# Both attention phases of a two-layer decoder trunk with the calls of TensorE, VectorE and ScalarE put in another order

## The edit

The loops over slots are written in another order for all three engines in both layers; the calls and what they compute stay. Scores go about half a slot to a slot ahead (`scores(4c+2)` at the end of slot 3 in place of the start of the next slot, `scores(4c+3)` and `scores(4c)` likewise). In L = 1 `turn_sample` goes behind `half_unit(3c+1, 0)`; in both layers a page and a `scores` come between it and `turn_new`. `sample_values` parts 1 to 3, `turn_weights` and `turned_out` are placed anew beside pages. On ScalarE and VectorE the calls follow; the L = 1 `turned_out` of the second head is folded into the first. `page_copied` is written as a count over a table of pages by engine, and gives the same engine for each page as before; `weighted_values` in L = 1 waits for one page copy more, as one more page is turned ahead of it.

TensorE's order and the waits, the whole of that part:

```diff
+DVE_PAGES = [(1, 3, 5, 7, 9, 11, 13, 15), (0, 4, 8, 12)]
+
 def page_copied(L, n):

-    if L == 0:
-        return ("kt_dve" if n % 2 else "kt_act"), n // 2 + 1
-    if n % 4 == 0:
-        return "kt_dve", NB * PG // 2 + n // 4 + 1
-    return "kt_act", NB * PG // 2 + 3 * (n // 4) + n % 4
+    on_dve = [i % 16 in DVE_PAGES[l] for l in range(2) for i in range(NB * PG)]
+    t = NB * PG * L + n
+    return ("kt_dve" if on_dve[t] else "kt_act"), sum(d == on_dve[t] for d in on_dve[:t + 1])
+
+def group_copied(L, grp):
+
+    last = {}
+    for n in range(4 * grp, 4 * grp + 4):
+        name, count = page_copied(L, n)
+        last[name] = count
+    return sorted(last.items())

 def first_slot(j):

@@ -747,9 +755,8 @@
         def turned_out(m):
             act.wait_ge(S["w_turned"], NTASK * L + m + 1)
             A(pt_blocks(m, 0), turned_blocks(m, 0), ACT.Copy).then_inc(S["pt_act"], 1)
-
-        def turned_out_second(m):
-            A(pt_blocks(m, 1), turned_blocks(m, 1), ACT.Copy).then_inc(S["pt_second"], 1)
+            if L == 1:
+                A(pt_blocks(m, 1), turned_blocks(m, 1), ACT.Copy).then_inc(S["pt_second"], 1)

         def values_out(c):
...
         def weighted_values(c):
             pe.wait_ge(S["pt_act"], NTASK * L + TT * (c + 1))
             pe.wait_ge(S["pt_second"], NTASK * L + TT * (c + 1))
-            name, count = page_copied(L, min(16 * c + 26, NB * PG - 2) if L == 0 else min(16 * c + 27, NB * PG - 1))
+            name, count = page_copied(L, min(16 * c + 26, NB * PG - 2) if L == 0 else min(16 * c + 28, NB * PG - 1))
             pe.wait_ge(S[name], count)
...
         def page_scores(grp):
             p, o, s = grp // 4, grp % 4 // 2, grp % 2
-            for n in ((4 * grp + 2, 4 * grp + 3) if L == 0 else (4 * grp, 4 * grp + 3)):
-                name, count = page_copied(L, n)
+            for name, count in group_copied(L, grp):
                 pe.wait_ge(S[name], count)
...
@@ -1957,20 +1953,18 @@
             if L == 0:
                 if o == 0:
                     if 1 <= c:
-                        scores(4 * (c - 1) + 2)
                         page_scores(4 * (c - 1) + 2)
                     if c < 4:
                         page(16 * c)
                         page(16 * c + 1)
                     if 1 <= c:
-                        turn_weights(4 * (c - 1) + 1)
                         page_scores(4 * (c - 1) + 3)
                     if c < 4:
                         page(16 * c + 2)
                         page(16 * c + 3)
+                    if 1 <= c:
+                        scores(4 * (c - 1) + 3)
                 elif o == 1:
-                    if 1 <= c:
-                        scores(4 * (c - 1) + 3)
                     if c < 4:
                         page(16 * c + 4)
                         page(16 * c + 5)
@@ -1979,6 +1973,7 @@
                         turn_sample(c - 1)
                     if c < 4:
                         page(16 * c + 6)
+                        scores(4 * c)
                     if 1 <= c:
                         turn_new(c - 1)
                     if c < 4:
@@ -1987,77 +1982,71 @@
                         sample_values(c - 1, 0)
                 elif o == 2:
                     if c < 4:
-                        scores(4 * c)
                         page_scores(4 * c)
                         page(16 * c + 8)
+                    if 1 <= c:
+                        sample_values(c - 1, 1)
+                        turn_weights(4 * (c - 1) + 3)
+                    if c < 4:
                         page(16 * c + 9)
-                    if 1 <= c:
-                        turn_weights(4 * (c - 1) + 3)
-                    if c < 4:
                         page_scores(4 * c + 1)
                         page(16 * c + 10)
-                    if 1 <= c:
-                        sample_values(c - 1, 1)
-                    if c < 4:
                         page(16 * c + 11)
                 elif o == 3:
-                    if c < 4:
+                    if 1 <= c:
+                        weighted_values(c - 1)
+                        sample_values(c - 1, 2)
+                    if c < 4:
+                        turn_weights(4 * c)
                         scores(4 * c + 1)
-                    if 1 <= c:
-                        weighted_values(c - 1)
-                    if c < 4:
                         if c >= 1:
                             pe.wait_ge(S["av_out"], CT * L + c)
                         page(16 * c + 12)
                         page(16 * c + 13)
-                        turn_weights(4 * c)
-                    if 1 <= c:
-                        sample_values(c - 1, 2)
-                    if c < 4:
                         page(16 * c + 14)
+                        page(16 * c + 15)
+                        scores(4 * c + 2)
                     if 1 <= c:
                         sample_values(c - 1, 3)
-                    if c < 4:
-                        page(16 * c + 15)
-                    if 1 <= c:
                         turn_rows(c - 1)
+                    if c < 4:
+                        turn_weights(4 * c + 1)
             else:
                 if o == 0:
                     if 1 <= c:
-                        scores(4 * (c - 1) + 2)
                         page_scores(4 * (c - 1) + 2)
                     if c < 4:
                         page(16 * c)
                         half_unit(3 * c, 0)
                         page(16 * c + 1)
+                        page(16 * c + 2)
                     if 1 <= c:
                         turn_weights(4 * (c - 1) + 1)
                         page_scores(4 * (c - 1) + 3)
                     if c < 4:
-                        page(16 * c + 2)
                         page(16 * c + 3)
+                    if 1 <= c:
+                        scores(4 * (c - 1) + 3)
                 elif o == 1:
-                    if 1 <= c:
-                        scores(4 * (c - 1) + 3)
                     if c < 4:
                         page(16 * c + 4)
                         half_unit(3 * c, 1)
                         page(16 * c + 5)
                     if 1 <= c:
                         turn_weights(4 * (c - 1) + 2)
-                        turn_sample(c - 1)
                     if c < 4:
                         page(16 * c + 6)
                         half_unit(3 * c + 1, 0)
+                elif o == 2:
+                    if 1 <= c:
+                        turn_sample(c - 1)
+                    if c < 4:
+                        page(16 * c + 7)
+                        scores(4 * c)
                     if 1 <= c:
                         turn_new(c - 1)
-                    if c < 4:
-                        page(16 * c + 7)
-                    if 1 <= c:
                         sample_values(c - 1, 0)
-                elif o == 2:
-                    if c < 4:
-                        scores(4 * c)
+                    if c < 4:
                         page_scores(4 * c)
                         page(16 * c + 8)
                         half_unit(3 * c + 1, 1)
...
                 elif o == 3:
                     if c < 4:
                         scores(4 * c + 1)
-                    if 1 <= c:
+                        page(16 * c + 12)
+                    if 1 <= c:
+                        sample_values(c - 1, 2)
                         weighted_values(c - 1)
                     if c < 4:
+                        half_unit(3 * c + 2, 0)
                         if c >= 1:
                             pe.wait_ge(S["av_out"], CT * L + c)
-                        page(16 * c + 12)
-                        half_unit(3 * c + 2, 0)
                         page(16 * c + 13)
+                    if 1 <= c:
+                        sample_values(c - 1, 3)
+                    if c < 4:
                         turn_weights(4 * c)
-                    if 1 <= c:
-                        sample_values(c - 1, 2)
-                    if c < 4:
                         page(16 * c + 14)
-                    if 1 <= c:
-                        sample_values(c - 1, 3)
-                    if c < 4:
                         half_unit(3 * c + 2, 1)
                         page(16 * c + 15)
                     if 1 <= c:
                         turn_rows(c - 1)
+                    if c < 4:
+                        scores(4 * c + 2)
```

ScalarE in L = 1, slot 1 of a chunk (the other slots, and VectorE, are reordered in the same way):

```diff
                 elif o == 1:
                     if 1 <= c:
                         prompt_softplus(4 * (c - 1) + 3)
-                    if c < 4:
+                        prompt_weights(4 * (c - 1) + 2)
+                    if c < 4:
+                        copy_page(16 * c + 5)
                         gate_out(c, 1)
                     if 1 <= c:
-                        prompt_weights(4 * (c - 1) + 2)
-                    if c < 4:
-                        copy_page(16 * c + 5)
+                        sample_weights(c - 1)
+                    if c < 4:
```

(119 more changed lines are left out.)

16 lines of the change are left out of this document (4 added, 12 removed).

## The computation

```python
def fox_attend(q, fq, qpos, k, fk, v, kpos):
    s = jnp.einsum("bqhd,bkhd->bhqk", q, k) * (HEAD_DIM ** -0.5)
    s = s + jnp.swapaxes(fq, 1, 2)[..., :, None] - jnp.swapaxes(fk, 1, 2)[..., None, :]
    s = jnp.where(kpos[None, :] <= qpos[:, None], s, -jnp.inf)
    p = jax.nn.softmax(s, axis=-1)
    return jnp.einsum("bhqk,bkhd->bqhd", p, v)

def sb_attend(q, qpos, k, v, kpos):
    z = jnp.einsum("bqhd,bkhd->bhqk", q, k) * (HEAD_DIM ** -0.5)
    mask = kpos[None, :] < qpos[:, None]
    log_keep = jnp.where(mask, jax.nn.log_sigmoid(-z), 0.0)
    later = lax.cumsum(log_keep, axis=3, reverse=True) - log_keep
    a = jnp.where(mask, jnp.exp(jax.nn.log_sigmoid(z) + later), 0.0)
    return jnp.einsum("bhqk,bkhd->bqhd", a, v)
...
for layer in range(2):
    h = rms_norm(x, g_mix[layer])
    x = x + mixer(h)                      # attention and side branch, projected
    h = rms_norm(x, g_mlp[layer])
    x = x + square(relu(h @ w_up[layer])) @ w_down[layer]
```

## Where the time went without the edit

| | us |
|---|---|
| time, median of 3 runs | 1612.54 (1610.97 to 1614.13) |
| time of the profiled execution | 1609.72 |
| its span on the core | 1608.1 |
| PE busy in the span | 1515.2 (94%) |
| DVE busy | 732.5 (46%) |
| ACT busy | 518.7 (32%) |
| first to last cache page turned (L1814) | 190.7 to 1100.4, in two stretches, to 323 and from the odd layer on |

### Profiler output for the unedited kernel

One profiled execution on the slowest core, in us unless ns is written; L12 is line 12 of the kernel. 1 busy time (PEld: TensorE's weight loads), 2 busy tenths in 40 slices (PEclk: granted clock), 3 DMA queues, 4 the chain that ended last, 5 costly groups with the idle time before them and its releaser, 6 DMA issues.

```text
span 1608.1 us, 30900 instructions
## 1 busy us (share of the span) xinstructions
PE 1515.2 (94%) x12030; PEld 1412.6 (88%) x12030; DVE 732.5 (46%) x1200; ACT 518.7 (32%) x776; POOL 66.0 (4%) x123
## 2 busy tenths in 40 slices
PE   7999998889999999999999889887999999999997
PEld 6998855569999999999999766765999999999996
DVE  5544554435444343343543464665554433334344
ACT  4211243323332131231321365556333322213122
POOL 4400000000000000000000110110000000000000
PEclk9999999989999999999999899998999999999998
DMA  6421667742223223223252436664322232322322
GB/s 174 110 70 41 184 178 234 224 133 79 79 79 92 79 78 90 78 81 91 85 151 78 146 118 189 179 191 143 95 79 79 80 90 79 92 78 78 92 79 73
DMA packets 241144, 178.74 MB, mean 111 GB/s; under 512 B 9941, under 2 KB 205081, under 8 KB 241051
## 3 DMA queue, kind: packets, MB, share of 16 engines
q1 hardware_dynamic: 237514, 172.29, 36.6%
q0 software_dynamic: 3536, 5.20, 1.0%
HBM read 170.20 MB, written 7.26 MB: 110 GB/s over the span
## 4 chain that ended last, share of the span: by engine, by line
PE 86%; ACT 5%; DVE 3%; issue 2%; SPq 2%; DMA 1%; POOL 0%; DVEq 0%; ACTq 0%
PE BP L1643 64%; PE BU L1942 4%; PE BP L1651 2%; PE BK L1814 2%; PE BD L1921 2%; PE BD L1895 2%; PE BD L1643 1%; PE BP L1865 1%; PE BP L1852 1%; PE BK L1875 1%; ACT KTB L724 1%; DMA VR<-in_cache_fox_v_dram 1%; SPq L443 1%; PE BD L1730 1%; PE BD L1902 0%
## 5 line engine op out<-in xcount | busy, mean ns | idle before, releaser
L610 ACT ACTIVATE WH<-WR 128x1024 fp32r<-128x1024 f32 x165 | 173.6, 1052 | 372.8 <-PE BP L1643 368.7
L985 DVE TENSOR_TENSOR WL<-WR,WH 128x1024 fp32r<-128x1024 f32 x188 | 231.4, 1231 | 39.3 <-ACT WH L600 17.3
L1643 PE MATMUL BP<-HH,WH 128*128 128x288 f32 x1120 | 239.7, 296 | 0.5 <-DVE WL L985 0.5
L1643 PE MATMUL BP<-HH,WL 128*128 128x288 f32 x1120 | 238.8, 295 | 0.0
L1643 PE MATMUL BP<-HL,WH 128*128 128x288 f32 x1120 | 238.8, 295 | 0.0
L1643 PE MATMUL BP<-H2H,WH 128*128 128x288 f32 x1024 | 219.0, 295 | 1.2 <-DVE WL L985 1.2
L1643 PE MATMUL BP<-H2L,WH 128*128 128x288 f32 x1024 | 218.7, 294 | 0.0
L1643 PE MATMUL BP<-H2H,WL 128*128 128x288 f32 x1024 | 217.1, 293 | 0.0
L1643 PEld LDWEIGHTS BP<-HH,WH 128*128 128x128 f32 x1120 | 179.8, 188 | 1.1 <-DVE WL L985 0.7
L1643 PEld LDWEIGHTS BP<-HH,WL 128*128 128x128 f32 x1120 | 179.9, 188 | 0.0
L1643 PEld LDWEIGHTS BP<-HL,WH 128*128 128x128 f32 x1120 | 179.9, 188 | 0.0
(11 more groups left out here) (353 smaller groups left out, 2010.0 us busy)
## 6 DMA issues: line engine op xcount, KB each, us to landing
WR<-in_w_up_dram SPq DMA_DIRECT2D x64, 512.0 KB, 4.0
WR<-in_w_down_dram SPq DMA_DIRECT2D x64, 512.0 KB, 3.6
KR<-in_cache_fox_k_dram SPq DMA_DIRECT2D x64, 256.0 KB, 3.0
KR<-in_cache_sb_k_dram SPq DMA_DIRECT2D x64, 256.0 KB, 2.8
VR<-in_cache_fox_v_dram SPq DMA_DIRECT2D x60, 256.0 KB, 3.0
VR<-in_cache_sb_v_dram SPq DMA_DIRECT2D x60, 256.0 KB, 3.3
WR<-in_w_in_odd_dram SPq DMA_DIRECT2D x24, 512.0 KB, 4.0
WR<-in_w_in_even_dram SPq DMA_DIRECT2D x20, 512.0 KB, 4.0
```

What stands on the lines that cost most here:

```text
L610: A(WH[1 - u][:], WR[1 - u][:], ACT.Copy).then_inc(S["w_high"], 1)
L985: V.tensor_tensor(WL[u][:], WR[u][:], WH[u][:].bitcast(F32), ALU.subtract).then_inc(S["w_low"], 1)
L1643: last = M(B[b + h][:, 0:TH], w[w0][:, k, :], x[:, k, h * TH:(h + 1) * TH], start=(k == 0 and n == 0), stop=(k == KT - 1 and n == 2))
```

## Expected

TensorE was taken to bound both attentions, its fixed order letting one waiting call hold up ready work. Waits won back and a better clock, less new waits, summed to 14 us: 1612.5 - 14 = 1598.5 us, range 1583 to 1615 us.

## Timing with the edit

Run time went down by 2.4%.

| | before | after |
|---|---|---|
| time, median of 4 runs, us | 1612.22 (1610.97 to 1614.13) | 1575.01 (1569.88 to 1577.53) |
| time of the profiled execution, us | 1609.72 | 1575.83 |
| its span, us | 1608.1 | 1574.2 |
| PE busy, us | 1515.2 (94%) | 1503.8 (96%) |
| mean granted clock of TensorE | 0.978 | 0.983 |

The changed kernel is faster: ratio 0.9762, 95% interval 0.9739 to 0.9785.

The account below looks back on a forecast made before the run.

Parts of the forecast that it names:

- 8 us of waits in the forgetting attention: Forgetting attention: 4 us back from the new tokens' turn and 4 us from the weighted sum's wait for cached values.
- 8 us of waits in the stick-breaking attention: Stick-breaking attention: 6 us back from waits for the pair's weights and 2 us from waits for the prompt's weights.
- 2 us by the clock: TensorE: the clock fell to 0.75 in a stretch with PE busy 15.5 of 20 us; fuller, it may return 2 us.
- 4 us of new waits: Set against the gain: where VectorE and ScalarE are each busy 15 of 20 us, their chains set the pace; 4 us.
- TensorE bounds both attentions and its in-order waits are what can be won: Both attentions: a waiting TensorE call holds up ready work; only PE's idle time and a better clock can be won.
- The turn of the pair: Stick-breaking attention: 8.5 us of waits in three places; half a projection unit and a slot boundary come first, 6 us back.
- The prompt's weights give back 2 us of 5.0: Stick-breaking attention: of the 5.0 us that waits for the prompt's weights cost, 2 us come back.
- the turn of the new tokens gives 4 us back: Forgetting attention: 6.2 us of waits in four places for the sample weights' copy; a page and scores between win 4 us.
- The load of the values there gives 4 us back: Forgetting attention: the weighted sum waits 6.2 us for a load; second part earlier and last part later win 4 us.
- the danger that was named as the way to a slower kernel: Earlier scores find their PSUM tile occupied and PE stops: 32 tasks at 0.5 us more than won, about 1625 us.

## Looking back

### Why the prediction missed: right in direction, far too small

The forecast was 14 us less: 8 us of waits in the forgetting attention, 8 us of waits in the stick-breaking attention and 2 us by the clock, less 4 us of new waits. The measured change was 37 us. So 12 us of TensorE's idle time were to go and 22.2 us went, and 2 us of its busy time were to go and 12.3 us went.

The main cause is in the stick-breaking attention, which fell from 242.3 to 219.0 us, and there it is chiefly the order on ScalarE. The exponential of the weights of a pair of sample sequences stood behind copies that themselves waited for TensorE, and that of a prompt task's weights stood, in most places, behind the next task's softplus steps. With the pair's exponential alone moved forward in the kernel before, this attention took 232.6 us, and the kernel 0.992 of its time; with the prompt's exponentials alone, 238.0 us. The new orders of ScalarE and VectorE under TensorE's old order gave 227.2 us; TensorE's order gives the last 8.2 us. With the stick-breaking layer changed alone the kernel took 1586.9 us.

Two steps of the forecast failed: the pricing of the stick-breaking waits by TensorE's own order alone, where ScalarE's order did more, and the 2 us for the clock.

Point by point:

- *TensorE bounds both attentions and its in-order waits are what can be won.* This held: of 34.5 us in the two attentions 22.2 are idle time of TensorE and 12.3 are busy time.
- *The turn of the pair (TensorE's transposes of its weights) moves behind half a projection unit and gives 6 us back.* All 10.5 us of waits went, but this was the step that failed in its reason: it looked at TensorE's order alone. Put back in the changed kernel, the turn cost this attention 1.5 us; the weights were nearly ready (2.9 us of waits), as ScalarE no longer made them late. In the kernel before, the move alone did take 8.2 us off. The two cures meet the same wait and don't add up.
- *The prompt's weights give back 2 us of 5.0.* The waits were 11.6 us over the whole stretch and 6.1 of them went. The 5.0 were read to 1080 us, and the attention ran on to 1134 us; two waits in the last chunk, of 2.2 and 4.4 us, were left out, and with them 1.9 us of the pair's. Here too ScalarE's order did most of it: its exponentials moved alone took 11.6 us of waits to 6.4.
- *A fuller TensorE gives back 2 us by its clock.* This term was the worst sized: busy time fell by 4.5 us in the forgetting and 7.8 us in the stick-breaking attention, with the same matmuls, and some 8 of these 12.3 us are the clock's by an estimate from lengths and granted clocks. It was the pair's wait that brought the clock down in the middle chunks: from 920 to 1080 us it was 0.97 before, 1.00 with either the pair's exponential or the pair's turn moved alone, and 0.96 with the prompt's exponentials moved alone, which leaves the pair's wait. In the middle chunks of the stick-breaking attention the granted clock went from 0.97 to 1.00, as the windows of one chunk before and of one after show:

```profile
991.80:1046.40 54.60, 48.28 (x446) 38.01 (x446) 31.23 (x46) 29.91 (x51) 5.01 (x3) 0.97 0.63 184
```

```profile
973.80:1022.30 48.50, 46.05 (x449) 36.67 (x448) 32.08 (x47) 29.79 (x50) 5.07 (x3) 1.00 0.69 207
```

  A chunk lost 6.1 us: idle time from 6.3 to 2.5 us, busy time from 48.3 to 46.1 us.
- *In the forgetting attention the turn of the new tokens gives 4 us back.* It gave 5.9 of 6.2. That this attention's idle time fell by 6.7 us, near the 8 forecast, is still partly luck: 2.1 us of waits for a copy of ScalarE's (`PA`) and 2.4 of 2.7 us of waits for VectorE to spread the pair's turned weights (`PTS`) went as well, which were not in the sum. No run moved a call of this attention by itself, so this bullet and the next are read from the waits.
- *The load of the values there gives 4 us back.* It gave none that shows: 6.2 us became 7.5 us, and waits for keys rose from 1.0 to 3.7 us. Over all traces the waits for values were 2.5 to 6.2 us with the old order in this layer and 4.2 to 7.5 us with the new one. The queue that issues the loads had little to give: from 249 to 325 us it waited 4.1 us. Its timeline before (start, time from first to last of four issues):

```profile
291.81 3.60 SPq L426 DMA_DIRECT2D KR<-in_cache_fox_k_dram  x4
296.18 3.59 SPq L444 DMA_DIRECT2D VR<-in_cache_fox_v_dram  x4
300.53 3.60 SPq L426 DMA_DIRECT2D KR<-in_cache_fox_k_dram  x4
304.91 3.60 SPq L444 DMA_DIRECT2D VR<-in_cache_fox_v_dram  x4
```

  Four loads start every 4.37 us, so the 32 of a chunk take 35 us, and the chunks between two `turn_rows` took 37.7 and 37.9 us before and 37.0 and 38.0 us after. In two later kernels with the same order in this layer the first of these chunks took 35.5 us and the second 37.0 and 37.3 us, and the queue had no wait in them. That this queue holds the middle chunks is read from the traces and was not tried by a kernel with fewer loads. In the changed kernel's trace nearly all of this attention's 11.2 us came before and behind them: 4.4 us up to the first `turn_rows` (a call at each chunk's end), 6.2 us in the last chunk.
- *New waits take 4 us.* About 10 came: the wait for VectorE to spread the pair's turned weights rose from 0.6 to 4.7 us in the stick-breaking attention, waits for keys by 2.7 us, and new were the copy of a prompt task's turned weights in the forgetting attention, 2.2 us, and scores on an occupied PSUM tile in the stick-breaking attention, 1.5 us. The last is the danger that was named as the way to a slower kernel, and it stayed small; in the forgetting attention such waits went from 1.0 us to none. Its price was also added up wrongly: 32 tasks at 0.5 us on 1612.5 us are 1628.5 and not 1625 us.

### What to carry to other kernels

When an engine in order waits for another, read the other engine's calls just ahead of the one that releases it: a call there that waits for the first engine makes a lockstep, and one call moved on the helper was worth at least as much here (9.7 us) as moving the waiting call behind other work (8.2 us). The two don't add up: beside the helper's new order the waiting call's place was worth 1.5 us. Size such a change over the whole stretch, its last chunk too, and count the busy time that a higher clock takes off beside the idle time.

### What the runs showed of the hardware

A single wait was followed by a stretch at the lower clock. Windows of TensorE alone in the kernel before (length, PE busy, granted clock, DMA share, GB/s) around the pair's turn:

```profile
1007.00:1010.20 3.20, 2.10 (x17) 1.00 0.91 268
1010.20:1013.10 2.90, 0.08 (x1) 0.92 0.77 224
1013.10:1015.10 2.00, 1.97 (x9) 0.50 0.01 2
1015.10:1017.00 1.90, 1.90 (x13) 0.75 0.00 0
1017.00:1019.00 2.00, 2.00 (x17) 1.00 0.54 131
```

TensorE had stood nearly idle for 2.9 us; then the clock was 0.50, which is 1.2 of 2.4 GHz, for 2 us, and 0.75 on average over the next 1.9 us. The eight transposes of the pair took 1.97 us there and 1.04 us in the changed kernel, where no such wait stood ahead of them. The Trainium skill, page "TensorE: Matmul & The Clock Gate", Part 1, says that the gate sets the clock by how busy the engine has been of late and that an idle engine falls to 1.2 GHz. These rows agree, with 0.50 behind 2.9 us at 0.08 us busy.

The Trainium skill, page "PSUM — Partial Sum Buffer", section "Engine vs sequencer instructions", calls ScalarE's queue strictly first in, first out. The timelines agree: in the kernel before, the pair's exponential came behind the two copies in all four chunks (1.7 us after the first of them in the one shown), and where it was written ahead it came ahead of them.

The forgetting attention itself took 150.4 us in the changed kernel and 146.2 to 146.3 us in the two later kernels with the same order there (the pair's turn put back, and TensorE's order of the other layer put back), with 4.2 to 4.5 us of waits for the values in place of 7.5: some 4 us of difference there is not the order's doing. With the old order there it took 159.2 to 161.6 us in five traces, so the new order's gain in it lies between 9 and 15 us.
